# Attention by pairs of heads: V held in the array, products spread over later steps, softmax divided out before the transposes

## The edit

V's block of 128 keys is held in the array, and the transposed exponentials of all query tiles of a group move through it: up to 512 columns, for the two heads of a pair into the two halves of the output's partitions. The 48 steps become eight groups (four pairs of heads, each with its 512-key tiles and then its 256-key tiles). A group's products are issued one block of keys in each of the steps that follow the group, and ScalarE and VectorE take the result out one and two steps after the last block. The row sums are divided out of the exponentials before the transposes, by VectorE, in place of the division of the result. There are four score banks and four exponential buffers in place of three and two, and the steps are issued one further ahead. The result comes out transposed, so that the transposes at the end fall away; its squares are summed by ScalarE and GpSimd over the pairs and by six products with a column of ones. Buffers move: the first row of split output weights goes to the place of the zeros that are being written out, and waits for that transfer; the two first residual loads and one of the early expert loads (1 MB) come later.

```diff
-        W_HIGH = [(part + j * D, ((j + 1) * D - 1) // TOK) for part, j in
-                  ((0, 0), (0, 1), (0, 3), (0, 4), (SLOT, 0), (SLOT, 1), (SLOT, 2), (0, 2))]
+        def freed(head):
+
+            return 2 * NT * (head // 2 + 1)
+        FREE = 2 * SLOT + DC * D
+        W_HIGH = [(FREE, 2 * NT)] + [(part + j * D, freed(((j + 1) * D - 1) // TOK)) for part, j in
+                                     ((0, 0), (0, 1), (0, 3), (SLOT, 0), (SLOT, 1), (SLOT, 2), (0, 2))]
         wo_high = [ring_parts[:, at:at + D] for at, _ in W_HIGH]
         wo_low = [ring_parts[:, 2 * SLOT + j * D:2 * SLOT + (j + 1) * D] for j in range(DC)]
...
-        at_high = mix_parts[:, LOWRANK:LOWRANK + LC * TOK].rearrange("p (c t) -> p c t", c=LC)
+        at_high = mix_parts[:, 4096:4096 + LC * TOK].rearrange("p (c t) -> p c t", c=LC)
         at_low = [part[:, at:at + TOK] for part, at in (
-            (mix_parts, LOWRANK + LC * TOK), (mix_parts, LC * TOK), (mix_parts, LOWRANK + UPW + GG), (ring_parts, 5 * D))]
-        prob = softm[:, 0:1024].rearrange("p (b n) -> p b n", b=2)
-        probT = softm[:, 1024:2048].rearrange("p (b n) -> p b n", b=2)
+            (mix_parts, 4096 + LC * TOK), (mix_parts, LOWRANK + UPW + GG), (mix_parts, LOWRANK + UPW + GG + TOK),
+            (xb_parts, 1792))]
+        prob = softm[:, 0:2048].rearrange("p (b n) -> p b n", b=4)
+        probT = [t.rearrange("p (k h q) -> p k h q", h=2, q=n) for t, n in (
+            (mix[:, 0:4096], 512), (tmp[:, 0:4096], 512), (tmp[:, 4 * D:5 * D], 256))]
...
         STATS_END = U_G + 4
         ZB = 4
 
-        ROWS_AT = {NT * (W_HIGH[j][1] + 1) + 1: j for j in range(LC)}
-        steps = [(h, i) for h in range(NH) for i in range(NT)]
+        ROWS_AT = {W_HIGH[j][1] + 1 + (j > 0): j for j in range(LC)}
+        groups = [(pair, tiles) for pair in range(NH // 2) for tiles in (range(PROMPT // P, NT), range(PROMPT // P))]
+        steps = [(2 * pair + k, i, at) for at, (pair, tiles) in enumerate(groups) for k in range(2) for i in tiles]
+        ends = [max(n for n, step in enumerate(steps) if step[2] == at) for at in range(len(groups))]
+        SCORE_BANKS = (0, 1, 2, 7)
+
+        def blocks_of(at):
+
+            return keys(groups[at][1][0])[1] // P
+
...
 
                     sp.wait_ge(g(f"x2st{i % 2}"), 16 * (i // 2))
                     sp.wait_ge(g("x2n"), 2 * i - 2)
                 sp.dma_start(tmp[:, (i % 2) * D:(i % 2 + 1) * D], xv[i]).then_inc(g(f"xr{i % 2}"), 16)
-            sp.wait_ge(g("gh"), 8)
-            load_res(0)
-            load_res(1)
...
             sp.wait_ge(g("ys_init"), 16)
-            sp.wait_ge(g("pv"), len(steps))
-            load_part(3, 3, 1)
+            sp.wait_ge(g("pv"), len(groups))
+            load_res(0)
+            load_res(1)
             load_part(3, 3, 2)
             for i in range(2, NT):
                 load_res(i)
...
             load_part(3, 3, 0)
+            load_part(3, 3, 1)
...
+                po.wait_ge(g("sc"), freed(LC + c))
                 po.wait_ge(g("ln"), c + 1)
                 po.tensor_copy(gg_high[c], gg[:, c, :]).then_inc(g("ggh"), 1)
                 po.wait_ge(g("ggh"), c + 1)
                 po.tensor_tensor(gg_low[c], gg[:, c, :], gg_high[c].bitcast(f32), ALU.subtract).then_inc(g("ggl"), 1)
             po.wait_ge(g("wout"), 16)
 
-            for j in (LC, LC + 1, LC + 2, LC + 3):
-                split_rows(j)
-            for c in range(LC):
-                split_branch(c)
+            def add_heads(at):
+                pair, tiles = groups[at]
+                t = slice(tiles[0] * P, (tiles[-1] + 1) * P)
+                po.wait_ge(g("asq"), at + 1)
+                if at >= 4:
+                    po.wait_ge(g("aqs"), at - 3)
+                po.tensor_tensor(att_ssq[:, t], att_ssq[:, t], att_sq[:, at % 2, 0:len(tiles) * P], ALU.add).then_inc(g("aqs"), 1)
+            split_rows(LC)
+            split_rows(LC + 1)
+            add_heads(2)
+            add_heads(3)
+            split_rows(LC + 2)
+            split_rows(LC + 3)
+            add_heads(4)
+            split_branch(0)
+            split_branch(1)
+            add_heads(5)
+            add_heads(6)
+            split_branch(2)
+            split_branch(3)
...
                 last.then_inc(g("up"), 1)
 
             def scores(n):
-                h, i = steps[n]
+                h, i, _ = steps[n]
                 k0, kn = keys(i)
...
+                    pe.wait_ge(g("pr"), n - 3)
+                pe.matmul(psum[SCORE_BANKS[n % 4]][:, 0:kn], qT[0:96, h, i * P:(i + 1) * P], kT[0:96, h, k0:k0 + kn],
                           start=True, stop=True).then_inc(g("sc"), 1)
 
             def turn(n):
                 kn = keys(steps[n][1])[1]
...
-                pe.wait_ge(g("pTe"), n + 1)
-                if n >= 1:
-                    pe.wait_ge(g("pve"), n)
-                for b in range(kn // P):
-                    last = pe.matmul(psum[5][:, 0:VH], probT[:, n % 2, b * P:(b + 1) * P],
-                                     V[:, k0 // P + b, h * VH:(h + 1) * VH], start=(b == 0), stop=(b == kn // P - 1))
-                last.then_inc(g("pv"), 1)
-
-            def turn_att(i):
-
-                pe.wait_ge(g("pve"), len(steps) - NT + i + 1)
-                if i < 2:
...
-                    pe.wait_ge(g("atT"), i - 1)
-                for c in range(LC):
-                    last = pe.transpose(psum[6 + i % 2][:, c * P:(c + 1) * P], att[:, i, c * P:(c + 1) * P], ident)
-                last.then_inc(g("atp"), 1)
+            def values(at, b):
+                pair, tiles = groups[at]
+                k0, kn = keys(tiles[0])
+                if b == 0:
+                    pe.wait_ge(g("pTe"), ends[at] + 1)
+                    if at >= 2:
+                        pe.wait_ge(g("atT"), at - 1)
+                for k in range(2):
+                    h = 2 * pair + k
+                    last = pe.matmul(psum[5 + at % 2][k * VH:(k + 1) * VH, 0:kn],
+                                     V[:, k0 // P + b, h * VH:(h + 1) * VH], turned_of(at)[:, b, k, :],
+                                     start=(b == 0), stop=(b == kn // P - 1))
+                if b == kn // P - 1:
+                    last.then_inc(g("pv"), 1)
...
-                if n + 2 < len(steps):
-                    scores(n + 2)
+                if n + 3 < len(steps):
+                    scores(n + 3)
                 turn(n)
-                if n >= 1:
-                    values(n - 1)
-                if n - 3 >= len(steps) - NT:
-                    turn_att(n - 3 - (len(steps) - NT))
-            values(len(steps) - 1)
-            for i in range(NT - 3, NT):
-                turn_att(i)
+                for at in range(len(groups)):
+                    if 0 <= n - ends[at] - 1 < blocks_of(at):
+                        values(at, n - ends[at] - 1)
+            for at in range(len(groups)):
+                for b in range(blocks_of(at)):
+                    if ends[at] + 1 + b >= len(steps):
+                        values(at, b)
+
+            def square_sums():
+                pe.wait_ge(g("asq"), len(groups))
+                pe.wait_ge(g("aqs"), len(groups) - 2)
+                for i in range(NT):
+                    last = pe.matmul(psum[0][:, i:i + 1], att_ssq[:, i * P:(i + 1) * P], ones[:, 0:1], start=(i == 0),
+                                     stop=(i == NT - 1), skip_group_check=True)
+                last.then_inc(g("asp"), 1)
 
...
                     for k in range(2):
                         if k == 1:
-                            pe.wait_ge(g("atT"), i + 1)
+                            pe.wait_ge(g("atT"), len(groups))
+                            if i == 0 and half == 0:
...
                 kn = keys(steps[n][1])[1]
                 k = n % 4
                 ac.wait_ge(g("mxd"), n + 1)
-                if n >= 2:
-
-                    ac.wait_ge(g("pT"), n - 1)
                 if n >= 4:
-                    ac.wait_ge(g("pve"), n - 3)
-                ac.activation(prob[:, n % 2, 0:kn], psum[n % 3][:, 0:kn], ACT.Exp, bias=nm[:, k:k + 1], scale=SCALE,
+
+                    ac.wait_ge(g("pT"), n - 3)
+                ac.activation(prob[:, n % 4, 0:kn], psum[SCORE_BANKS[n % 4]][:, 0:kn], ACT.Exp, bias=nm[:, k:k + 1], scale=SCALE,
                               accum_out=rs[:, k:k + 1]).then_inc(g("pr"), 1)
 
             def pt_out(n):
-                kn = keys(steps[n][1])[1]
+                h, i, at = steps[n]
+                kn = keys(i)[1]
+                q0 = (i - groups[at][1][0]) * P
                 ac.wait_ge(g("pT"), n + 1)
-                if n >= 2:
-                    ac.wait_ge(g("pv"), n - 1)
-                ac.activation(probT[:, n % 2, 0:kn], psum[3 + n % 2][:, 0:kn], ACT.Copy).then_inc(g("pTe"), 1)
+                back = 2 if at % 2 else 4
+                if at >= back:
+                    ac.wait_ge(g("pv"), at - back + 1)
```

(165 more changed lines are left out.)

11 lines of the change are left out of this document (4 added, 7 removed).

## What the kernel has to compute

```python
q = (rmsnorm(q_lat, q_norm) @ w_q_up).reshape(b, s, 8, 64 + 32)
kv = (rmsnorm(kv_lat, kv_norm) @ w_kv_up).reshape(b, s, 8, 64 + 64)
k_nope, v = kv[..., :64], kv[..., 64:]
def block(args):                      # 128 queries at a time, all keys of the sequence
    qn, qp = args
    scores = (einsum('bqhd,bkhd->bhqk', qn, k_nope) + einsum('bqhr,bkr->bhqk', qp, k_pe)) * scale
    p = softmax(scores, axis=-1)
    return einsum('bhqk,bkhd->bqhd', p, v)
...
mixed = concatenate([rmsnorm(att, att_out_norm), rmsnorm(lru, lru_out_norm)], axis=-1)
x = x + mixed @ w_out
x = x + hier_moe(rmsnorm(x, norm2), ...)
```

## Where the time went without the edit

| what | value |
|---|---|
| median of the runs | 810.84 us (804.96 to 812.05) |
| profiled execution, its own time | 817.23 us |
| profiled execution, span | 815.4 us |
| TensorE clock granted over the span, share of full speed | 0.929 |
| TensorE busy, share of the span | 85% |
| VectorE, ScalarE, GpSimd busy | 48%, 32%, 18% |

### One profiled run, no edit

One profiled execution on the slowest core, in us unless ns is written; L12 is line 12 of the kernel. 1 busy time (PEld: TensorE's weight loads), 2 busy tenths in 40 slices (PEclk: granted clock), 3 DMA queues, 4 the chain that ended last, 5 costly groups with the idle time before them and its releaser, 6 DMA issues.

```text
span 815.4 us, 11266 instructions
## 1 busy us (share of the span) xinstructions
PE 693.5 (85%) x3926; PEld 463.7 (57%) x3926; DVE 394.2 (48%) x814; ACT 260.0 (32%) x493; POOL 146.5 (18%) x116
## 2 busy tenths in 40 slices
PE   2899999999899999999954997967877886877975
PEld 2888877865486687788843553533434433434431
DVE  3682786499865556577867222221121221121217
ACT  4616877447454367411110111101110111010113
POOL 4253441039012323000002010001000000000031
PEclk9999999999897699999975999999999999999987
DMA  6812200200794000332377999999999999999978
GB/s 192 233 54 57 52 26 1 110 1 27 284 211 125 1 1 2 129 129 81 126 282 268 417 418 420 421 420 418 418 420 420 419 420 419 419 419 420 415 268 328
DMA packets 60325, 197.61 MB, mean 242 GB/s; under 512 B 8192, under 2 KB 21632, under 8 KB 50048
## 3 DMA queue, kind: packets, MB, share of 16 engines
q1 hardware_dynamic: 47264, 162.53, 52.2%
q0 software_dynamic: 4896, 17.83, 5.7%
q10 hardware_dynamic: 8128, 16.78, 5.4%
HBM read 169.86 MB, written 27.26 MB: 242 GB/s over the span
## 4 chain that ended last, share of the span: by engine, by line
PE 46%; DMA 20%; SPq 16%; DVE 12%; issue 3%; ACT 2%; POOL 1%; POOLq 0%; ACTq 0%; DVEq 0%
PE bank L651 13%; DMA ring<-in_w_up 10%; SPq L445 10%; PE bank L806 8%; DMA mix<-in_w_up 7%; SPq L451 5%; PE bank L694 5%; PE bank L856 4%; PE bank L713 4%; PE bank L881 2%; PE bank L703 2%; PE bank L614 2%; DVE ring L1448 2%; PE bank L769 1%; DVE ring L1424 1%
## 5 line engine op out<-in xcount | busy, mean ns | idle before, releaser
L856 PE MATMUL bank<-ring,tmp 128*64 128x256 f32 x896 | 114.6, 415 | 41.8 <-DMA ring<-in_w_up 41.0
L856 PEld LDWEIGHTS bank<-ring,tmp 128*64 128x64 f32 x896 | 69.0, 149 | 92.0 <-issue 34.2
L651 PE MATMUL bank<-u_high,w_high 128*128 128x256 f32 (+3 forms) x224 | 79.3, 354 | 3.5 <-DVE u_low L1317 3.0
L1150 ACT ACTIVATE rope<-bank 64x256 f32<-64x256 f32 x40 | 15.1, 378 | 208.8 <-PE bank L856 208.8
L1586 DVE SCALAR_TENSOR_TENSOR rope<-rope,bank 64x256 f32<-64x256 f32 x40 | 16.6, 415 | 131.3 <-ACT rope L1150 130.6
L651 PE MATMUL bank<-u_low,w_high 128*128 128x256 f32 (+3 forms) x224 | 76.4, 341 | 0.0
L651 PE MATMUL bank<-u_high,w_low 128*128 128x256 f32 (+3 forms) x224 | 76.4, 341 | 0.0
L1596 DVE COPY rope<-bank 128x128 f32<-128x128 f32 x40 | 11.7, 292 | 120.1 <-PE bank L867 120.1
L856 PE MATMUL bank<-mix,tmp 128*64 128x256 f32 x384 | 48.7, 412 | 19.2 <-DMA mix<-in_w_up 19.2
L881 PE MATMUL bank<-ring,rope 128*64 128x512 f32 x224 | 54.2, 605 | 0.0
L694 PE MATMUL bank<-ring 96*128 96x512 f32 (+1 forms) x96 | 53.3, 643 | 0.3 <-ACT ring L1042 0.3
(11 more groups left out here) (259 smaller groups left out, 1187.9 us busy)
## 6 DMA issues: line engine op xcount, KB each, us to landing
ring<-in_w_up SPq DMA_DIRECT2D x28, 1024.0 KB, 25.7
ring<-in_w_down SPq DMA_DIRECT2D x28, 1024.0 KB, 26.2
ring<-in_w_gate SPq DMA_DIRECT2D x28, 1024.0 KB, 24.7
mix<-in_w_gate SPq DMA_DIRECT2D x12, 1024.0 KB, 24.2
mix<-in_w_up SPq DMA_DIRECT2D x12, 1024.0 KB, 25.6
mix<-in_w_down SPq DMA_DIRECT2D x12, 1024.0 KB, 26.5
expert_rows<-mix ACTq DMA_DIRECT2D x80, 128.0 KB, 7.3
expert_rows<-ring SPq DMA_DIRECT2D x1, 7168.0 KB, 44.5
```

The costliest lines, as they stand in the source:

```text
L651: last = pe.matmul(psum[u % ZB][0:m, 0:tn], w[:, t % W_RING, k, 0:m], x[:, k, t0:t0 + tn], start=(k == 0 and p == 0), stop=(k == DC - 1 an ...
L856: last = pe.matmul(psum[q][t * WB:(t + 1) * WB, 0:F], xT[:, j, c, q * WB:(q + 1) * WB], w[:, (t * DC + c) * F:(t * DC + c + 1) * F], start ...
```

## Measured

New time over old: 1.0176, so slower.

The kernel takes 824.0 us after the change (median of 10 runs, 818.87 to 825.62) and 810.73 us before (10 runs, 803.7 to 812.73). The ratio is 1.0176, with a 95% interval of 1.0142 to 1.021: 13.3 us slower. The profiled execution of after took 821.44 us, with a span of 819.6 us. Runs over 1.5% above the fastest of their kernel are left out of every median and ratio here, and the profile of before (817.23 us) was such a run, so that a second trace of that kernel stands among the experiments.

A forecast was written before the change was run, and what follows sets the result against it. The prediction took TensorE to set the attention's pace at full clock. Its terms, -16 + 8 + 2.5 + 3 us, came to about -2.5 us, giving 808 us, range 794 to 826.

The forecast's parts named there:

- The stop for the zeros: Attention step 13, about 246 us: ScalarE waits for the zeros to be written, stopping the steps for some 8 us.
- The end of the attention: GpSimd's last two splits follow a sum; output projection starts no sooner after the last step than today; no term given.
- 3 us for a low clock behind the new pauses: TensorE's clock was expected to be low behind the pauses the change brings, adding 3 us.
- The moved load: The 1 MB moved into the experts' stream was to cost about 2.5 us at 418 GB/s.
- The gain in the steps: Attention steps: 16 us saved, some 8 from less work a pair and perhaps 8 from a shorter slow stretch.
- Half of it: Attention, about 252 to 286 us: denser products shorten TensorE's slow-clock stretch, perhaps 8 us saved.
- The other half: Attention at full clock: VectorE, ScalarE and TensorE at 19 to 20 us a pair against 22 us, some 8 us saved.
- The strongest way to the other side: The stop drops the clock for the rest of the attention, 15 us a head; kernel 825 us; slower overall 0.30.

The follow-up runs named there:

- second trace of before: The kernel before, unchanged, profiled once more: one run of 809.2 us, span 807.4 us.
- all three undone: The kernel after with the first split row in the rotary tables' place, GpSimd's last two splits ahead of the sum, the 1 MB load behind the attention: 806.66 us.

## Review

### Why the prediction was wrong

It forecast 808 us, a little faster than before; the kernel took 824.0 us, 13.3 us slower. The main cause is two waits that the change brought with its new places and orders, and both were measured by taking them away. With GpSimd's last two splits put ahead of the sum of squares, and nothing else changed, the kernel took 815.24 us, 8.8 us less. With the first split row put where no transfer writes zeros, it took 817.81 us, 6.2 us less. With both, and the moved 1 MB load put back, it took 806.66 us, 17.3 us less.

- **The stop for the zeros, forecast at 8 us: about right.** ScalarE stood for 7.28 us until the zeros had left, and taking the wait away was worth 6.2 us.
- **The end of the attention, forecast as no later than before: wrong, and the largest miss.** The prediction saw that GpSimd's last two splits stand behind a sum that needs the last long group. It concluded "so the output projection starts no sooner after the last step than today", and gave this no term in its sum. The projection did start early, 2.1 us after the last transposes (5.8 us in a second, ordinary trace of the kernel before), but on two of the other branch's four pieces only. GpSimd had waited 11.39 us for the squares of the last long group before it made the sum, and the two splits written behind the sum came after it. TensorE waited 2.26 and 1.40 us for them, and worked at a granted clock of 0.55 (nearly all at the 1.2 GHz level) from 325 to 335 us. From the first product to the first result it took 15.5 us, and 7.3 us with the splits put first. Counted from the last transposes, the first result came after 17.6 us, against 11.6 us in the second trace of before and 9.4 us with the splits put first: the order of two lines turned a gain of 2.2 us at this place into a loss of 6.0 us. The forecast's 3 us for a low clock behind the new pauses stood for this, and for the stop, together.
- **The moved load, forecast at 2.5 us: about right.** Moved alone in the kernel before, it took the time to 811.26 us, a ratio of 1.0035 (0.9982 to 1.0088), which does not settle it. In the traces the experts' part is 2.2 us shorter with the load put back (404.6 us against 406.8), and the other runs leave 1.0 to 2.4 us for it.
- **The gain in the steps, forecast at 16 us: mis-sized, and the second thing that failed.** Half of it was to come from shortening the slow stretch of TensorE's clock in the profile of before. Between 245 and 290 us that profile had two stretches at 0.50; two other traces with the same attention had one each and end their steps 8.3 and 8.9 us earlier, so that an ordinary run had not that much to win. The other half came from putting each engine's work for a pair at 19 to 20 us and taking that for the pace. With the three side effects undone the steps took 93.9 us from the first to the last transposes, 23.5 us a pair, and 97.3 us in the second trace of before: 3.4 us are won. The work was sized nearly right: VectorE was busy for 19.0 us a pair and TensorE for 20.5 us, only ScalarE for less, 15.1 us. A long multiplication took 569 ns in the mean, twice the 284 ns of the one it replaced and the upper end of the forecast; the products with V fell from 46.9 to 23.2 us, 5.8 us a pair where 4.8 us were forecast. But VectorE and TensorE are not full at the same time. The products fall into the steps that follow a group, so that VectorE is full in the long steps (9.65 us of 10, TensorE 7.20) and TensorE in the short ones (10.00, VectorE 7.49). With VectorE's multiplication left out (nothing is then divided by the row sums) the steps took 81.7 us, 12.2 us less.
- **The strongest way to the other side came near the number by luck.** It named 825 us, from a clock that stays low for the rest of the attention after the stop. The clock did not stay low: it was back at 1.00 at 265 to 275 us. It fell again later (0.66 at 285 to 295 us), but so it did in the kernel without the stop (0.59 at 275 to 285 us).

The sum, then: 8.8 us for the splits, 6.2 us for the zeros, about 2 us for the load, and some 2 to 4 us back from the new products make up the 13.3 us. In the traces this gain is 3.7 us at the projection's first result: with all three undone the steps begin 2.0 us later than in the second trace of before, are 3.4 us shorter, and the first result follows them 2.3 us sooner. That the new products are a gain at all is not shown: with all three undone the ratio to before is 0.9977, and its interval (0.9944 to 1.001) reaches no difference.

Behind the first of the two waits for GpSimd, of 2.26 us, the granted clock went from 1.00 (until 325 us) to 0.50 (326 to 336 us); with the waits taken away it was 1.00 from 325 to 335 us. The Trainium skill, "TensorE: Matmul & The Clock Gate", in Part 1 on the clock gate, says that the array falls to half rate when it has been idle. The trace agrees in its direction. Which wait lowers the clock is not the same in every execution: of the waits of 1.22 and 1.88 us in the attention of before, the first did in one trace, the second in another, and both in the third.

### What to carry to other kernels

Work that is queued on an engine is held by what stands ahead of it, also by what it doesn't need: when a change puts a new wait into an engine's order, look for who waits for the entries behind it, and put those that the next stage needs first. When one engine's work is halved by giving another more, lay the work of both out step by step; an average over a group of steps hides that they take turns at being full. And take a second trace of the kernel before when its profiled run is well above its median, since a gain that rests on a slow stretch of one run may not be there in the next.

### What the runs showed that was not expected

VectorE's multiplication took up to five times as long when it began while a GpSimd instruction was running. In the trace of after a long one took 0.49 us as a rule, and 2.37 us once, in this timeline (GpSimd's line first):

```profile
278.92 3.20 POOL L552 TENSOR_TENSOR ring_parts<-ring,ring_parts 128x1024 fp32r<-128x1024 f32 x1
...
280.03 2.37 DVE L1517 TENSOR_SCALAR softm<-softm,small 128x512 f32<-128x512 f32 x1
```

It began 1.11 us after GpSimd's subtraction of two tensors and ended 0.28 us after it (282.40 against 282.12), and TensorE then had been idle for 3.27 us. Four other multiplications of this trace were lengthened in the same way (to 0.76, 0.86, 0.96 and 1.81 us), and ended 0.15 to 0.29 us after the GpSimd instruction in which they began. The long case came again in the kernel with all three undone (2.38 us at 275.26 us, and the clock 0.61 at 275 to 285 us). The Trainium skill, "SBUF — State Buffer", in "Who interferes with whom", says that VectorE and GpSimd share a pair of ports, and that, where an operation of VectorE of this kind takes both of its pairs, whichever engine comes second is blocked until the first is done. The trace agrees: the one that began second ended when the first had ended. That this multiplication takes both pairs no run here shows. In the kernel with all three undone six multiplications were lengthened in this way, by an estimated 5.6 us together (over 0.49 us for a long one and 0.35 us for a short one). How much of the 12.2 us for the multiplication is this blocking and how much its own work was not separated.

A multiplication of 26 us of VectorE's time, spread over 94 us, cost 12.2 us; and the two waits of 2.26 and 1.40 us on TensorE cost 8.2 us with the clock behind them, more than twice their own length.
